# Four own projections of the last gate moved behind the hand-over from projections to branches, with picks and loads reordered

## The edit

The last four own blocks (`gb`) leave the projections' fills and become jobs `own` 0 to 3 in the branches' plan: by TensorE beside the first turned values, the queries' turn and a key sum; ScalarE copies them out without a function and sends them to DRAM. Their sigmoid is now one ScalarE operation on the loaded `gb`, ahead of the turned gate's copy. The four weight blocks are loaded behind the inverse's store, behind its first loads, and later as slots come free. The last eight picks and the step that hides the rest go from the slots before the elimination to behind it, ahead of the queries' convolution; GpSimd's mask of the inverse stands one slot earlier. The copy of the index keys (`kiT`) goes out ahead of an own weight block, the first two loads of values behind the inverse's loads, and the loads of tokens 1 ahead of them. Left out of the diff below: places of buffers in SBUF (one home of values moves into `logs`), arguments handed on, waits on the new semaphores, and the matching entry of each engine's table.

```diff
@@ -130,6 +130,7 @@
+LATE_OWN = 4
 TILE_ORDER = [NT - 1] + list(range(NT - 1))
@@ -347,6 +348,8 @@
         self.slots = len(self.features)
+        self.late = self.own[-LATE_OWN:]
+        self.in_slots = len(self.own) - LATE_OWN
         fills = [("small", 0), ("qi", 0), ("qi", 1), ("small", 1), ("qi", 2), ("qi", 3), ("small", 2), ("cw",), ("small_turned",)]
@@ -358,7 +361,7 @@
                 fills += [("kk", n - 2, g) for g in range(3)]
-            upto = 2 + -(-(len(self.own) - 2) * (n + 1) // self.slots)
+            upto = 2 + -(-(self.in_slots - 2) * (n + 1) // self.slots)
             for o in range(at, upto):
@@ -371,12 +374,13 @@
-        self.saved_no = {key: n for n, key in enumerate(k for k in fills if k[0] in self.BY_DRAM)}
+        self.saved_no = {key: n for n, key in enumerate(
+            [k for k in fills if k[0] in self.BY_DRAM] + [(what, i) for what, i, _ in self.late])}
         self.own_no = {}
...
                 self.own_no[key] = o
-        self.own_last = {o: max(self.no[k] for k, v in self.own_no.items() if v == o) + 1 for o in range(len(self.own))}
+        self.own_last = {o: max(self.no[k] for k, v in self.own_no.items() if v == o) + 1 for o in range(self.in_slots)}
...
@@ -560,13 +565,15 @@
         load_own(2)
+        read(sp, ("small", last_span))
+        sp.dma_start(kiT[DH:P], kiT[0:DH]).then_inc(ki_twice, 16)
         load_own(3)
         sp.dma_start(mask[:], mask_tab).then_inc(mask_in, 16)
-        read(sp, ("small", last_span))
-        sp.dma_start(kiT[DH:P], kiT[0:DH]).then_inc(ki_twice, 16)
         o = 4
         for n in range(plan.slots):
-            upto = max(o, 2 + -(-(len(plan.own) - 2) * (n + 1) // plan.slots))
+            upto = max(o, 2 + -(-(plan.in_slots - 2) * (n + 1) // plan.slots))
+            if n == plan.slots - 3:
+                upto = plan.in_slots
             if n and n + 3 <= plan.slots:
@@ -575,7 +582,7 @@
             if n == plan.slots - 2:
-                early_loads(sp, save_inverse)
+                early_loads(sp, save_inverse, load_own)
             if n == 1:
@@ -634,7 +641,7 @@
                 nc.gpsimd.memset(diagonal, 1.0).then_inc(lanes_ready, 1)
-            if n == 2 * H + KA + 1:
+            if n == 2 * H + KA:
                 pool.wait_ge(solved, 2 * (BLK - 1))
@@ -1010,18 +1017,18 @@
                 make_u(n - 2)
-            for _ in range(1 if n < H else 4):
-                if rounds < TOPK // 8:
-                    pick()
-                    rounds += 1
-                    if rounds == TOPK // 8:
-                        hide()
+            for _ in range(1 if n < H else 4 if n < H + KA else 0):
+                pick()
+                rounds += 1
             if n == H + KA:
...
             if n == 2 * H + KA:
+                for _ in range(rounds, TOPK // 8):
+                    pick()
+                hide()
                 convolve_queries()
@@ -1055,12 +1062,12 @@
     S = range(len(spans(T)))
-    head = [[("row",), ("q_norm",)]] + [[("vtr", f, g)] + ([("turn_x", 0)] if (f, g) == (0, 2) else []) for f in range(2) for g in range(3)]
-    head += [[("qT",)]]
+    head = [[("row",), ("q_norm",)], [("own", 0)]] + [[("vtr", 0, g)] for g in range(3)] + [[("turn_x", 0), ("own", 1)]]
+    head += [[("vtr", 1, g)] for g in range(3)] + [[("qT",), ("own", 2)]]
     for f in range(2):
...
                  [("ksum", f, 2)]]
-    head += [[("ksq", f)] + [("ksum", f, s) for s in S] for f in range(2, KA)]
+    head += [[("ksq", f)] + [("ksum", f, s) for s in S] + ([("own", 3)] if f == 2 else []) for f in range(2, KA)]
     head += [[("kexp", f) for f in range(KA)], [("knorm", f) for f in range(KA)]] + [[("band", c)] for c in range(4)]
...
@@ -1196,18 +1203,20 @@
         load_tokens(sp, 0)
+
+    def early_loads(sp, save_inverse, load_own):
+
+        save_inverse(sp)
+        load_own(saves.plan.in_slots)
+        load_tokens(sp, 1)
+        load_inverse(sp, 0)
+        load_inverse(sp, 1)
+        load_own(saves.plan.in_slots + 1)
         load_values(sp, 0)
         load_values(sp, 1)
-
-    def early_loads(sp, save_inverse):
-
-        save_inverse(sp)
-        load_inverse(sp, 0)
-        load_inverse(sp, 1)
         sp.wait_ge(saves.step, HIDE_STEPS)
...
         sp.dma_start(table_sb[:], table).then_inc(tables_loaded, 16)
-        load_tokens(sp, 1)
         with nc.allow_non_contiguous_dma(reason="one weight per partition"):
@@ -1221,6 +1230,10 @@
+        def load_late(i):
+            wait_filled(sp, ("own", i - Weights.OWN_RAW))
+            weights.load_own(sp, saves.plan.in_slots + i)
+
         def load_key(f):
@@ -1229,9 +1242,11 @@
         load_key(1)
+        load_late(2)
         load_values(sp, 3)
...
         load_key(3)
+        load_late(3)
         read(sp, ("row",))
@@ -1257,13 +1272,13 @@
     def on_gpsimd(pool):
+        pool.wait_ge(saves.x, 16)
+        nc.gpsimd.memset(X[:, 0], 0.0).then_inc(x_zeroed, 1)
+        nc.gpsimd.memset(X[:, 1], 0.0).then_inc(x_zeroed, 1)
         pool.wait_ge(saves.step, HIDE_STEPS)
...
         nc.gpsimd.memset(flip[:], 0.0).then_inc(made, 1)
-        pool.wait_ge(saves.x, 16)
-        nc.gpsimd.memset(X[:, 0], 0.0).then_inc(x_zeroed, 1)
-        nc.gpsimd.memset(X[:, 1], 0.0).then_inc(x_zeroed, 1)
         pool.wait_ge(made, 3)
@@ -1299,6 +1314,12 @@
             last.then_inc(filled, 1)
+
+        def late_own(i):
+            out, o = job("own", i), saves.plan.in_slots + i
+            pe.wait_ge(weights.own_loaded[o % Weights.OWN_RAW], 16 * (o // Weights.OWN_RAW + 1))
+            exact_product(nc, out[:, 0:2 * P], [h_own[:, k, HALO:] for k in range(KD)],
+                          [weights.own[:, o % Weights.OWN_RAW, k] for k in range(KD)]).then_inc(filled, 1)
...
@@ -1664,6 +1685,16 @@
     def on_scalar(act):
+        def keep_own(i):
+            what, n, _ = saves.plan.late[i]
+            m = saves.plan.saved_no[what, n]
+            slot, kept = m % Plan.STAGES, m // Plan.STAGES
+            act.wait_ge(saves.stage[slot], 16 * kept)
+            wait_filled(act, ("own", i))
+            nc.scalar.activation(stage[:, slot, 0:2 * P], bank_of(("own", i))[:, 0:2 * P], ACT.Copy).then_inc(read_act, 1)
+            read(act, ("own", i))
+            act.dma_start(dram[what][:, 2 * P * n:2 * P * n + 2 * P], stage[:, slot, 0:2 * P]).then_inc(saves.stage[slot], 16)
+
         def gate_queries():
...
@@ -1747,6 +1779,8 @@
                 wait_filled(act, ("qT",))
+            if f == 2 and s == 0:
+                wait_filled(act, ("vtr", 2, 2))
             wait_filled(act, ("ksum", f, s))
@@ -1773,11 +1807,13 @@
         def keep_gate():
+            act.wait_ge(last_w.gates_in, 32)
+            nc.scalar.activation(last_w.gb, last_w.gb, ACT.Sigmoid).then_inc(last_w.gated, 1)
             wait_filled(act, ("logit", H - 1, NC - 1))
...
-        walk({"gate_queries": gate_queries, "own_queries": own_queries, "kt": keys, "VN": new_values, "Y6": keep_y6, "W6": keep_w6,
+        walk({"own": keep_own, "gate_queries": gate_queries, "own_queries": own_queries, "kt": keys, "VN": new_values, "Y6": keep_y6, "W6": keep_w6,
               "QS": weigh_queries, "out_norm": out_norm, "oT": keep_outputs, "q_norm": q_norm,
...
```

More of the change, by code:

```diff
@@ L443, in __init__ @@
         self.raw, self.own = sb("w_raw", [P, self.RAW, KD, P]), sb("own_raw", [P, self.OWN_RAW, KD, 2 * P])
+        self.h_own = sb("h_own", [P, KD, P + HALO])
         self.high, self.low = sb("w_high", [P, self.SPLIT, KD, P], F32R), sb("w_low", [P, self.SPLIT, KD, P], F32R)
@@ L1084, in branches_plan, with branches @@
     return plan + [("outputs", LAST, g) for g in range(2)] + [("out_norm",)] + [("ya", c) for c in range(NCH)] + [("oT", g) for g in range(2)]
-JOBS_BY_ACT = ("qs", "kt", "Y6", "W6", "QS", "ksum", "turnp", "gturn", "oT")
+JOBS_BY_ACT = ("own", "qs", "kt", "Y6", "W6", "QS", "ksum", "turnp", "gturn", "oT")
 JOBS_BY_DVE = ("row", "vtr", "qT", "vt", "Y5", "Z", "ZT", "at", "logit", "band", "ya")
-def branches(nc, keep, place, banks, saves, consts, decay, own_decay, yq, hidden, qa, gdn_norm_w, rel_bias, table, q_norm_w, k_norm_w, dram, gT, oT, last_w):
+def branches(nc, keep, place, banks, saves, consts, decay, own_decay, yq, hidden, qa, gdn_norm_w, rel_bias, table, q_norm_w, k_norm_w, dram, gT, oT, last_w, weights, h_own, stage):
     whole, neg_here, to_end, norm_k, inv_k, out_weight = decay
@@ L1116, in branches @@
     logit, LOGITS = logs, KA
-    values_in = [vraw[:, 0], vraw[:, 1], last_w.value_home, vraw[:, 0]]
+    values_in = [vraw[:, 0], vraw[:, 1], logs[:, 2], vraw[:, 0]]
     band_rev = vraw.rearrange("p s t -> p (s t)")[:, 0:H * 2 * P].rearrange("p (h j) -> p h j", h=H)
@@ L1489, in project_mixed @@
                           [last_w.wa[:, k, COLS[c]] for k in range(KA)]).then_inc(filled, 1)
-        walk({"ya": project_mixed, "own_queries": own_queries, "vt": turn_tiles("vt", yv, RING), "kt": turn_tiles("kt", yk, KEYS),
```

(17 more changed lines are left out.)

## The computation

```python
def hybrid_layer(x, ...):
    h = rms_norm(x, norm_w)
    p = h @ w_in
    (qa, ka, va, za, qi, ki, wi, qb, kb, vb, zb, bb, ab, ga, gb) = split_columns(p)
    ya = sparse_attention(qa, ka, va, qi, ki, wi, rel_bias, q_norm_w, k_norm_w)  # indexer picks 256 keys
    ya = (ya * silu(za)) @ w_proj_a
    qkv = causal_depthwise_conv_silu(concatenate([qb, kb, vb]), conv_w)
    q_b, k_b = l2_norm(qg), l2_norm(kg)
    o_b = gated_delta_rule(q_b, k_b, v_b, g, beta)   # chunks; the inverse of (eye + A) in each
    yb = (rms_norm(o_b, gdn_norm_w) * silu(zb)) @ w_proj_b
    m = sigmoid(ga) * ya + sigmoid(gb) * yb
    return x + m @ w_out
```

## Where the time went without the edit

| what | value |
|---|---|
| time, median of 3 (lowest to highest) | 656.88 us (655.97 to 662.49) |
| the profiled execution, time and span | 654.15 us, 652.5 us |
| TensorE busy, of the span | 603.0 us, 92% |
| VectorE, ScalarE, GpSimd busy | 70%, 46%, 23% |
| TensorE busy and granted clock, 400 to 410 us | 10.00 us, 1.00 |
| the same, 410 to 420 us | 6.03 us, 0.94 |
| the same, 420 to 424 and 424 to 428 us | 2.67 us at 0.50, 4.00 us at 0.80 |
| TensorE busy in 440-450, 450-460, 460-470, 470-480, 480-490, 490-500 us | 5.92, 8.15, 8.32, 7.79, 7.68, 10.00 us |
| VectorE busy, 300 to 400 us and 420 to 430 us | 97.89 us, 0.00 us |
| one MAX8 (L909), one MATCH_REPLACE8 (L911) of a pick | 1242 ns, 1225 ns |

### Its profile

One profiled execution on the slowest core, in us unless ns is written; L12 is line 12 of the kernel. 1 busy time (PEld: TensorE's weight loads), 2 busy tenths in 40 slices (PEclk: granted clock), 3 DMA queues, 4 the chain that ended last, 5 costly groups with the idle time before them and its releaser, 6 DMA issues.

```text
span 652.5 us, 11230 instructions; the slowest of 8 cores (646.1 to 652.5 us)
## 1 busy us (share of the span) xinstructions
PE 603.0 (92%) x4471; PEld 544.7 (83%) x4471; DVE 455.3 (70%) x711; ACT 302.1 (46%) x632; POOL 148.4 (23%) x104
## 2 busy tenths in 40 slices
PE   3697999999999999999999999696879999999887
PEld 2596799999999999999999999694667888888543
DVE  3841466798888699999999999606378766556410
ACT  6634534466867553123344143116573766462500
POOL 1342206333533112232334333110003000000000
PEclk9998999999999999999999999897999989999999
DMA  7947029636787652695353432959444444195910
GB/s 187 285 86 183 1 60 298 185 86 194 227 230 234 201 174 89 95 308 168 87 158 126 133 118 94 324 131 286 106 109 105 107 106 104 48 297 178 341 39 32
DMA packets 125782, 103.03 MB, mean 158 GB/s; under 512 B 25012, under 2 KB 114316, under 8 KB 125660
## 3 DMA queue, kind: packets, MB, share of 16 engines
q1 hardware_dynamic: 108468, 82.04, 45.8%
q10 hardware_dynamic: 17264, 20.29, 9.0%
HBM read 80.04 MB, written 22.00 MB: 156 GB/s over the span
## 4 chain that ended last, share of the span: by engine, by line
PE 86%; ACT 5%; DMA 5%; DVE 2%; SPq 1%; issue 1%; POOL 0%; DVEq 0%; ACTq 0%
PE bank L97 17%; PE bank L88 14%; PE bank L89 14%; PE bank L90 14%; PE bank L1344 3%; PE bank L1308 3%; PE bank L1393 3%; PE bank L715 2%; PE bank L1373 2%; DMA own_raw<-in_w_in 2%; PE bank L1386 2%; PE bank L701 2%; PE bank L1472 2%; PE bank L1450 1%; DMA xt<-in_x_hist 1%; DMA early_free<-early_free 1%
## 5 line engine op out<-in xcount | busy, mean ns | idle before, releaser
L88 PE MATMUL bank<-h_high,w_high 128*128 128x352 f32 (+3 forms) x600 | 197.6, 329 | 0.0
L89 PE MATMUL bank<-h_low,w_high 128*128 128x352 f32 (+3 forms) x600 | 193.1, 322 | 0.0
L90 PE MATMUL bank<-h_high,w_low 128*128 128x352 f32 (+3 forms) x600 | 192.7, 321 | 0.0
L88 PEld LDWEIGHTS bank<-h_high,w_high 128*128 128x128 f32 (+1 forms) x600 | 112.6, 188 | 1.9 <-ACT early_free L770 1.3
L89 PEld LDWEIGHTS bank<-h_low,w_high 128*128 128x128 f32 (+1 forms) x600 | 112.3, 187 | 0.6
L90 PEld LDWEIGHTS bank<-h_high,w_low 128*128 128x128 f32 (+1 forms) x600 | 112.3, 187 | 0.2
L931 DVE SCALAR_TENSOR_TENSOR early_free<-early_free,cw 128x1040 f32<-128x1040 f32 x48 | 82.4, 1716 | 14.8 <-ACT early_free L808 13.6
L770 ACT ACTIVATE early_free<-bank 128x352 f32<-128x352 f32 (+3 forms) x77 | 32.1, 448 | 99.6 <-PE bank L90 88.3
L606 POOL CAST w_high<-w_raw 128x1024 fp32r<-128x1024 f32 x24 | 29.4, 1225 | 198.5 <-PE bank L90 192.8
L608 POOL TENSOR_TENSOR w_low<-w_raw,w_high 128x1024 fp32r<-128x1024 f32 x24 | 65.7, 2739 | 2.0
L97 PE MATMUL bank<-own_raw,h_own 128*128 128x256 f32 x256 | 60.0, 389 | 5.3 <-DMA own_raw<-in_w_in 5.3
(11 more groups left out here) (228 smaller groups left out, 962.1 us busy)
## 6 DMA issues: line engine op xcount, KB each, us to landing
own_raw<-in_w_in SPq DMA_DIRECT2D x22, 1024.0 KB, 8.8
w_raw<-in_w_in SPq DMA_DIRECT2D x24, 512.0 KB, 7.9
y_dram<-early_free ACTq DMA_DIRECT2D x16, 576.0 KB, 3.5
branch_space<-y_dram SPq DMA_DIRECT2D x18, 512.0 KB, 5.9
early_free<-grow_dram SPq DMA_DIRECT2D x8, 576.0 KB, 5.9
U_dram<-early_free ACTq DMA_DIRECT2D x8, 576.0 KB, 3.8
xt<-in_x_hist SPq DMA_DIRECT2D x8, 512.0 KB, 8.7
branch_space<-U_dram SPq DMA_DIRECT2D x8, 512.0 KB, 8.3
```

The costliest lines, as they stand in the source:

```text
L88: nc.tensor.matmul(out, w_high, x_high, start=(k == 0), stop=False)
L89: nc.tensor.matmul(out, w_high, x_low, start=False, stop=False)
L90: last = nc.tensor.matmul(out, w_low, x_high, start=False, stop=(k == len(ws) - 1))
```

## Forecast, written ahead of the run

The prediction took TensorE, busy for 92% of the span, to bound the kernel, so its idle and slow time counts. It summed 9 + 7 + 2 - 3 = 15 us off 656.9 us to 642 us, range 634 to 651 us.

## Measured

New time over old: 0.9755, so faster.

The changed kernel takes 641.25 us (median of 4 runs, 639.03 to 642.4) where the kernel before takes 657.3 us: a ratio of 0.9755, 95% interval 0.9712 to 0.9799. The profiled execution took 639.03 us. Some executions run longer at a lower granted clock, two of five in the last experiment; the ratios leave them out, the medians do not.

What follows compares the result with a forecast made beforehand.

Steps and rivals of the forecast that it cites:

- The weight wait and its clock: Around the hand-over: TensorE's 5.3 us wait for an own projection's weights and about 3.6 us of lowered clock go, about 9 us.
- The index keys' copy: Far ahead of the hand-over: the earlier copy of the index keys takes about 2 us off a 3.6 us TensorE wait.
- 7 us of idle time filled behind the hand-over: Between 440 and 500 us: four moved projections, 13.8 us together, fill 7 us of TensorE's 12.1 us idle time.
- VectorE late by 3 us at the new begin: At the branches' begin: VectorE finishes the query convolution after 415 us, as before, so its first branch evictions wait some 3 us.
- The final sigmoid: In the branches: the final sigmoid, now one ScalarE operation with a table load, costs no more than it saves.
- The way to the other side: At the hand-over: late weights, inverse, values and keys crowd 40 us of transfers; late values hold the start over 15 us, giving 660 us.

Runs made afterwards that it cites:

- the last experiment: The changed kernel with ScalarE's copies of own 2 and own 3 put behind the square of the next keys: 639.29 us, ratio 0.973 to the kernel before.

## Afterwards

### Why the prediction was right, and which of its steps missed

**The main cause.** The hand-over is the first TensorE matmul of the branches. The kernel became 16 us faster because the hand-over comes 24.2 us earlier (433.1 to 408.9 us, mean of the cores) and only 10.0 us of that are spent again behind it. That makes 14.2 us in the mean of the cores; the time is that of the slowest core, which gained 16 us. Of the 24.2 us about 14 are the four own projections that now stand behind the hand-over. Most of the rest is the wait for the weights of an own projection, 5.3 us as a mean of the cores before and 0.4 us after, with the lowered clock behind it. With the kernel before and only those weights loaded earlier, the time fell by 1.1%, to 648.64 us.

The early hand-over is worth this only with the early inverse, as the loads are ordered here. With the eight late picks ahead of the elimination again and GpSimd's mask of the inverse back in its slot, the hand-over still came at 410.8 us, but TensorE then waited 13.5 to 17.6 us, and the kernel took 662.49 us, 0.7% more than before. With only the picks put back, GpSimd stood 29.93 us at the mask with the splits of the next weights behind it, TensorE waited 13.1 us for a split, and the kernel was no faster than before (656.4 us, ratio 1.0024).

**The sum.** The prediction took 15 us off, to 642 us; 641.25 us was measured. Its terms:

- *The weight wait and its clock, 9 us.* Right in its mechanism, and a little too high. The wait is gone, and with the weights loaded early in the kernel before, 7.7 us went from the stretch ahead of the hand-over. The 9 us were read from one core.
- *The index keys' copy, 2 us.* Mis-sized. The 3.6 us wait was that of the slowest core; the mean of all eight was 1.2 us before and 0.3 us after, so 0.9 us went.
- *7 us of idle time filled behind the hand-over.* A little too high. TensorE spends 14.6 us on the moved projections there, and the stretch grew by 10.0 us, so 4.6 us were saved net; 1.2 us of the growth is the sigmoid's wait (below), which leaves 5.8 us filled. With the projections and the sigmoid put back, and the rest of the change kept, the kernel took 644.1 us (ratio 0.9823 against 0.9755), which prices the move at 4.5 us. The first two projections took the place of a 4.1 us wait for copies of turned values. The third and fourth filled next to nothing. The gaps near them are TensorE's waits for squares of keys, 5.2 us before and 4.5 us after as means of the cores. ScalarE copies the result of such a projection ahead of the square, so TensorE ran the projection and then still waited 1.77 and 1.81 us. With ScalarE's order turned around at these two places the waits fell from 4.5 to 1.0 us and the stretch behind the hand-over was 2.8 us shorter; the gain in time is within the uncertainty (ratio 0.973 against 0.9755).
- *VectorE late by 3 us at the new begin.* This step failed. The prediction took VectorE's total as fixed and put the convolution's end after 415 us. VectorE was through with it at 406.8 us, and idle for 5.79 us before the first eviction of the branches. VectorE's total was not fixed: the eight TENSOR_SCALARs of the convolution took 1.68 us in place of 9.14 us, since they no longer run beside GpSimd's mask and weight split (picks do, and they are not slowed), and VectorE's whole busy time fell from 455.3 to 446.6 us. With 9.14 us the convolution would have ended at 414.3 us, 2.3 us after the hand-over of that core, by an estimate from these rows: near the wait that was counted.
- *The final sigmoid, nothing.* This step missed by a little. Its table load of 1.28 us and its 1.06 us stand ahead of a copy that TensorE needs, and TensorE waits 1.2 us for that copy on every core, a wait that the kernel before does not have.

Behind the hand-over the misses cancel. 1.2 us less were filled and the sigmoid cost 1.2 us, against 3 us of VectorE that did not come, so the stretch grew by 10.0 us where the prediction's terms give 9.8 us. That is luck, not a sound count.

**The way to the other side.** The prediction said that the branch loads could crowd and that late values could hold the start for over 15 us, to 660 us. This did not happen in the change, where the inverse's store is issued at 379.71 us and the first loads behind it are out before the hand-over. With the late picks and the mask put back it did, at 662.49 us. TensorE stopped at the bias table, a load of 47.9 KB that stands behind the inverse's loads in SyncE's order and early in TensorE's. The values that the prediction named were late too: they landed near 431 us, by an estimate from their issue and the median landing time, where TensorE would have used them at about 419 us.

**What stays open.** The kernel with the projections put back is 4.5 us faster than the one before with early weights only (0.9823 against 0.9893). How this divides among the early inverse, the order of the loads and the index keys' copy was not tried one by one. Nor was the late inverse tried with the bias table and the values ahead of its store, so its own cost is not told apart from that of the order of loads behind it.

### What to carry to other kernels

Work moved behind a hand-over gains only what the next stage can start with: before moving the hand-over, list everything the next stage waits for first, and move the slowest of these (here the inverse, through the order of VectorE's work, and with it all that SyncE issues behind its store) at least as far. What an early input is worth hangs on its lead over the hand-over and on what is queued behind it. With the weights loaded early alone, the inverse was stored 22.5 us ahead of the hand-over, and the stretch behind it grew by 1.8 us. With picks and mask put back in the changed kernel, it was stored 16.7 us ahead, with a weight block and the loads of tokens 1 between it and the bias table, and the stretch grew by 18.4 us. And a filler fills a gap only if the engine that reads its result has nothing urgent behind it in its order: place the copy of the result behind the next step that TensorE needs (here that took 3.5 us of waits away; a gain in time was not shown).

### What the runs showed of the hardware that was not expected

The same eight TENSOR_SCALARs on VectorE took 1.68 us with GpSimd nearly idle, 9.14 us beside GpSimd's mask and one weight split in the kernel before, and 12.05 us beside the mask and two splits with the picks put back alone. The group ended about when GpSimd did: in that last kernel VectorE's group ended at 399.5 us and GpSimd's second split at 399.4 us. MAX8 was not slowed: while the mask ran in the changed kernel (375.13 to 379.68 us) a MAX8 took 1.23 us, as elsewhere. The row of VectorE's timeline with the picks put back alone, and rows of the changed kernel beside the mask:

```profile
387.44 12.05 DVE L993 TENSOR_SCALAR yq<-raw_q,cw 128x128 f32<-128x128 f32 x8
```

```profile
374.98 1.23 DVE L916 MAX8 top<-score 128x8 f32<-128x1040 f32 x1
376.25 0.09 DVE L918 MATCH_VALUE_LOAD score<-top,score 128x8 f32 x1
376.32 1.23 DVE L918 MATCH_REPLACE8 score<-top,score 128x1040 f32<-128x1040 f32 x1
```

So the picks are a good neighbour for GpSimd's mask, and the convolution is a bad one. The Trainium skill, page "SBUF — State Buffer", section "Who interferes with whom", states that a VectorE instruction of the tensor_scalar kind can take the port pair that VectorE shares with GpSimd, where the later one to issue is blocked until the other is done, and that an instruction with at most one SBUF input outside the two-port modes does not contend. The trace agrees with both: 9.14 and 12.05 us against 1.68 us for the TENSOR_SCALARs, and 1.23 us unchanged for MAX8.

An issue on SyncE can itself be slow. Two loads of tokens (512 KB each) took 1.00 us to issue at 434.44 us in the kernel with the projections put back, 3.15 us at 386.32 us in the changed kernel, and 12.21 us at 397.65 us, behind the inverse's store and a weight block, in the one with picks and mask put back. The DMA engines' busy share was 0.98 around the fastest of these (434 to 436 us) and around the slowest (397.6 to 409.9 us), so that share does not explain it, and the cause was not tested. What stands behind in SyncE's order is issued later for it: the bias table went out 27.8 us after the inverse's store there, 24.4 us in the changed kernel.
